# State outputs in 64-column halves, and decay tables made by ScalarE, in a two-block kernel on one core

**Trace summary.** The page is one execution under the profiler, slowest core; times in us unless marked ns, Lnnn a source line. Parts: engine busy times, 40 slices in busy tenths (PEclk is TensorE's granted clock), DMA queues, the critical chain, the costliest instruction groups (busy, mean ns, idle before and its releaser), DMA issues.

```text
span 1424.7 us, 23295 instructions
## 1 busy us (share of the span) xinstructions
PE 1394.7 (98%) x9058; PEld 1284.1 (90%) x9058; DVE 1020.5 (72%) x1836; ACT 521.8 (37%) x953; POOL 268.9 (19%) x235
## 2 busy tenths in 40 slices
PE   7999999999999999999999999999999999999998
PEld 6788889999999999999999997888889978888886
DVE  5566747989788887544444447888789897778887
ACT  5545464311344331000000006444457585644444
POOL 1000036344254445332333310000000000000000
PEclk9999999999999999999999999999999999999999
DMA  6545444699899999999999995555544333465552
GB/s 236 178 148 177 169 149 171 205 412 401 352 368 382 374 357 397 416 416 418 416 416 417 416 413 183 199 186 180 177 170 167 119 115 115 156 209 189 189 193 89
DMA packets 67198, 371.90 MB, mean 261 GB/s; under 512 B 7970, under 2 KB 8482, under 8 KB 34867
## 3 DMA queue, kind: packets, MB, share of 16 engines
q1 hardware_dynamic: 37440, 266.45, 50.3%
q0 software_dynamic: 27648, 100.68, 18.0%
q10 hardware_dynamic: 2034, 3.76, 0.7%
HBM read 369.81 MB, written 1.05 MB: 260 GB/s over the span
## 4 chain that ended last, share of the span: by engine, by line
PE 73%; DVE 14%; ACT 6%; DMA 4%; issue 3%; POOL 0%; DVEq 0%; SPq 0%; ACTq 0%; POOLq 0%
PE ps L754 26%; PE ps L1062 18%; PE ps L787 11%; PE ps L1013 9%; PE ps L789 5%; DMA raw<-in_experts 3%; ACT xt_plain L1547 3%; DVE wlo L569 2%; DVE hi_plain L2107 2%; DVE xt_plain L2221 2%; DVE lo_plain L2107 2%; DVE arena L2210 1%; DVE XT L1917 1%; PE ps L786 1%; DVE arena L2532 1%
## 5 line engine op out<-in xcount | busy, mean ns | idle before, releaser
L1013 PE MATMUL ps<-arena,raw 128*128 128x160 f32 x2048 | 284.6, 300 | 3.8 <-DMA raw<-in_experts 2.7
L1013 PEld LDWEIGHTS ps<-arena,raw 128*128 128x128 f32 x2048 | 279.2, 190 | 6.5 <-ACT arena L1521 2.7
L1062 PE MATMUL ps<-arena,raw 128*128 (+1 forms) x2048 | 279.2, 299 | 0.5 <-DMA raw<-in_experts 0.5
L1062 PEld LDWEIGHTS ps<-arena,raw 128*128 128x128 f32 x2048 | 278.3, 190 | 1.2 <-issue 1.2
L787 PE MATMUL ps<-XT,whi 128*128 128x512 f32 x704 | 249.6, 399 | 1.2 <-DVE wlo L569 1.0
L552 ACT ACTIVATE whi<-raw 128x1024 fp32r<-128x1024 f32 x152 | 159.7, 1060 | 228.4 <-PE ps L754 108.8
L569 DVE TENSOR_TENSOR wlo<-raw,whi 128x1024 fp32r<-128x1024 f32 x138 | 167.1, 1220 | 67.1 <-ACT whi L552 66.2
L754 PE MATMUL ps<-whi,XT 128*128 128x512 f32 x592 | 184.8, 393 | 3.3 <-DVE XT L1917 1.5
L789 PE MATMUL ps<-XT,wlo 128*128 128x256 f32 x616 | 172.8, 281 | 0.0
L1641 ACT ACTIVATE whi<-raw 128x1024 fp32r<-128x1024 f32 x96 | 101.9, 1062 | 155.8 <-PE ps L787 101.6
L787 PEld LDWEIGHTS ps<-XT,whi 128*128 128x128 f32 x704 | 129.4, 188 | 28.4 <-DVE wlo L569 2.1
(11 more groups left out here) (312 smaller groups left out, 1855.8 us busy)
## 6 DMA issues: line engine op xcount, KB each, us to landing
raw<-in_experts SPq DMA_DIRECT2D x128, 1024.0 KB, 8.0
raw<-in_panels SPq DMA_DIRECT2D x58, 1024.0 KB, 4.9
raw<-in_ffa SPq DMA_DIRECT2D x33, 1024.0 KB, 4.9
raw<-in_ffb SPq DMA_DIRECT2D x33, 1024.0 KB, 4.8
arena<-in_row_post ACTq DMA_DIRECT2D x4, 512.0 KB, 5.0
X<-in_x SPq DMA_DIRECT2D x2, 512.0 KB, 5.8
hi_plain<-in_peer_u,arena POOLq DMA_INDIRECT x48, 9.2
lo_plain<-in_peer_u,arena POOLq DMA_INDIRECT x48, 9.5
```

Source lines behind the costliest of these rows:

```text
L1013: last = pe.matmul(out[:, 0:TD], w[:, k], XF[:, k, :], start=k == 0, stop=k == NK - 1)
L1062: last = pe.matmul(t_bank("ffa", k // 2)[:, at:at + TD], w[:, P * k:P * k + P], G[:, c, :], start=False, stop=False, skip_group_check=True)
```

**Timings so far.**

| | us |
|---|---|
| median of 3 runs | 1424.74 |
| lowest and highest | 1423.51, 1426.53 |
| the profiled execution | 1426.47 |
| its span, first to last instruction | 1424.7 |
| TensorE busy in it | 1394.7 |
| VectorE busy | 1020.5 |
| ScalarE busy | 521.8 |
| GpSimd busy | 268.9 |

**Reference program.**

```python
# GLA: every token of a chunk of 64 queries the state after its chunk
def step(state, inp):
    dec, kv, qq = inp
    state = dec[..., None] * state + kv
    out = jnp.einsum('bchk,bhkv->bchv', qq, state)
    return state, out

# SSM: chunks of 128 tokens, 16 heads
def segsum(a):
    t = a.shape[-1]
    rep = jnp.broadcast_to(a[..., :, None], a.shape + (t,))
    rep = jnp.where(jnp.tril(jnp.ones((t, t), dtype=bool), -1), rep, 0.0)
    ss = jnp.cumsum(rep, axis=-2)
    return jnp.where(jnp.tril(jnp.ones((t, t), dtype=bool)), ss, -jnp.inf)
...
a_cs = jnp.cumsum(a, axis=-1)
decay = jnp.exp(segsum(a))
cb = jnp.einsum('bclgn,bcsgn->bgcls', cm, bm)
y_diag = jnp.einsum('bgjcls,bcsgjp->bclgjp', cb[:, :, None] * decay, x)
```

**Modification.** The GLA state outputs of the two chunks of a half are written into the two halves of the rows of one bank (results `o0`, `o1` in place of `oe0`, `oo0`, `oe1`, `oo1`): the stationary side is 64 tokens of the queries instead of 128, and VectorE copies a whole bank at once. With two names less in the rotation, all later results that rotate move by two banks.

The decays are computed with the triangle [k > s] stationary (`after_gt`, a float32r copy of MGT made by ScalarE) and with a[k] times [k <= l] moving, 512 float32r columns for four heads, in two products that add up in the bank: one with a rounded to float32r (ADH) and one with what is left (ADL). These tables, 2 for each chunk and 16 heads in each, are made by ScalarE, one scaled copy of MLE for each head: those of chunk 0 in four groups behind a Silu of the convolution, those of chunk 1 in four groups behind each copy to token order. VectorE's tables go; it rounds the steps and forms the rest ahead of `ad_ready`.

```diff
-_use(*[(n, "dve") for n in ("oe0", "oo0", "oe1", "oo1")])
+_use(("o0", "dve"), ("o1", "dve"))
...
-        TA = [TA0, Cut(at_aout)(SSM_H, P)]
+        at_z = 2048 + XC * (T + CONVW - 1) + XC * T
+        TA = [[rounded(SSM_H * P, at) for at in ats]
+              for ats in ((at_ta0, at_z), (at_aout, at_aout - 6144 + 3072))]
...
             for tt in range(NT):
-                for j, name in enumerate((f"oe{tt}", f"oo{tt}")):
-                    claim(pe, name)
-                    for h in range(GLA_H):
-                        last = pe.matmul(bank(name)[:, P * h:P * h + P], QT[:, h, P * tt:P * tt + P],
-                                         ST[:, 2 * tt + j, h, :],
-                                         start=True, stop=True)
-                    last.then_inc(main_done, 1)
+                claim(pe, f"o{tt}")
+                for h in range(GLA_H):
+                    for j in range(2):
+                        t = P * tt + CH * j
+                        last = pe.matmul(bank(f"o{tt}")[CH * j:CH * j + CH, P * h:P * h + P], QT[:, h, t:t + CH],
+                                         ST[:, 2 * tt + j, h, :], start=True, stop=True)
+                last.then_inc(main_done, 1)
...
                 for q in range(4):
                     claim(pe, f"ss{4 * c + q}")
-                    for j in range(4):
-                        last = pe.matmul(bank(f"ss{4 * c + q}")[:, P * j:P * j + P], TA[c][:, 4 * q + j, :], MLE,
-                                         start=True, stop=True)
+                    for n, part in enumerate(TA[c]):
+                        last = pe.matmul(bank(f"ss{4 * c + q}"), after_gt, part[:, 512 * q:512 * q + 512],
+                                         start=n == 0, stop=n == 1)
                     last.then_inc(main_done, 1)
...
+            def step_tables(c, heads):
+
+                act.wait_ge(pool_const2, 9)
+                act.wait_ge(ad_ready, 1)
+                if c == 0 and heads[0] == 0:
+                    act.activation(after_gt, MGT, ACT.Copy)
+                for h in heads:
+                    for part, steps in zip(TA[c], (ADH, ADL)):
+                        last = act.activation(part[:, P * h:P * h + P], MLE, ACT.Copy, scale=steps[:, c, h:h + 1])
+                if heads[-1] == SSM_H - 1:
+                    last.then_inc(ta_ready, 1)
+
             conv_first(1)
             for j in range(2, 6):
                 conv_first(j)
                 conv_act(j - 2)
+                step_tables(0, range(4 * j - 8, 4 * j - 4))
             conv_act(4)
             split_to(S_AQ + 3)
             conv_act(5)
             for j in range(4):
                 to_tokens(j)
+                step_tables(1, range(4 * j, 4 * j + 4))
...
             for tt in range(NT):
-                for j, name in enumerate((f"oe{tt}", f"oo{tt}")):
-                    b = take(name)
-                    rows = slice(CH * j, CH * j + CH)
-                    read_done(dve.tensor_copy(O[rows, tt, :], b[rows, :]))
+                b = take(f"o{tt}")
+                read_done(dve.tensor_copy(O[:, tt, :], b))
...
-            ins.then_inc(ad_ready, 1)
+            link(ins)
+            link(dve.tensor_copy(adh, AD.rearrange("p t h -> p (t h)")))
+            dve.tensor_tensor(ADL, AD, ADH, ALU.subtract).then_inc(ad_ready, 1)
...
-            for c in range(2):
-                split_to(S_AQ + 2 + c)
-                dve.tensor_tensor(TA[c], MGT.unsqueeze(1).broadcast_to([P, SSM_H, P]),
-                                  AD[:, c, :].unsqueeze(2).broadcast_to([P, SSM_H, P]), ALU.mult).then_inc(ta_ready, 1)
+            split_to(S_AQ + 3)
```

More of the change, by code:

```diff
@@ L284, in program @@
         lo_plain = nc.alloc_sbuf_tensor_at("lo_plain", [P, NBUF, PART], f32, offset=weights_at + 4 * NBUF * PART)
+        arena_at = nc.sbuf_base
         arena = sb("arena", [P, P * T])
+        ROUND_AT = 8224
+        arena_r = nc.alloc_sbuf_tensor_at("arena_r", [P, P * T - ROUND_AT], f32r, offset=arena_at + 4 * ROUND_AT)
         X = sb("X", [P, NT, D])
@@ L405, in program @@
         SSTATE = cut(2, 512)
+        at_ta0 = cut.at
         TA0 = cut(SSM_H, P)
@@ L408, in program, with rounded @@
         DTT = cut(T)
+        ADL = cut(NT, SSM_H)
+        def rounded(n, at=None):
+            at = cut.at if at is None else at
+            cut.at = max(cut.at, at + n)
+            return arena_r[:, at - ROUND_AT:at - ROUND_AT + n]
+        adh = rounded(NT * SSM_H)
+        ADH = adh.bitcast(f32).rearrange("p (t h) -> p t h", t=NT)
+        after_gt = rounded(P)
         prf = PR.rearrange("p a b c -> p (a b c)")
@@ L2006, in _ @@
             split_to(28)
-            after("oo1")
+            after("o1")
             link(dve.tensor_tensor(OSQ, O, O, ALU.mult))
```

**Effect.** The kernel now needs 0.94% more time.

The changed kernel takes **1438.67 us** (median of 4 runs, 1436.91 to 1441.71). Beside it the kernel before takes 1425.38 us (4 runs, 1423.51 to 1426.53). The ratio is 1.0094, with a 95% interval of 1.0083 to 1.0106: slower by 0.9%. The profiled execution took 1438.8 us, of which 1437.1 are the span; before they were 1426.47 and 1424.7. The forecast was 1436.3 us, between 1431.5 and 1441.5.

A forecast was written before the change was run, and what follows sets the result against it. TensorE was taken to work almost without a gap, with VectorE full and ScalarE 9.3 us free. 3.0 + 3.7 + 7.1 + 0.5 - 1.74, less 0.95, gave +11.6 us: 1436.3 us, range 1431.5 to 1441.5.

The forecast's parts named there:

- state outputs: TensorE's 32 state-output instructions with half the stationary columns start every 0.082 instead of 0.111 us; 0.95 us saved.
- rival 3: TensorE's clock falls to half in pauses ahead of the first decays' last bank; 1438.7 us for one slow part, chance 0.30.
- round 1: First convolution round: ScalarE's copies ahead of the rounding make TensorE start at 1090.98 instead of 1087.99; +3.0 us.
- rounds 2 to 4: Later convolution rounds take 6.8 us against the 5.76 TensorE needs, with 1.6 us in the last; +3.7 us.
- transposes to the ak parts: Second-half tables between copies to token order delay the first decays on ScalarE; 15.2 us instead of 8.1, +7.1.
- ak parts: Stage before the second decays: late VectorE delivers the third part 0.6 us after TensorE wants it; +0.5 us.
- second decays: On TensorE's path, 8 products of 512 columns take 1.83 instead of 3.57 us; -1.74 us.
- scores: Where VectorE takes over after the attention products: all terms arrive as a delay of +11.6 us, carried whole behind it.
- The loop: Convolution start, Silu, copies, rounding, low part and rows over ScalarE, VectorE and TensorE close a round of 6.8 us.
- Even if every free moment were used: Bound on ScalarE: 19.2 us of copies against 9.3 us free, so the first decay exponentials end 9.9 us later.
- Rival 2: Copies partly hidden on ScalarE: perfect packing gives +7.7 us, 1432.4; slightly cheaper copies give 1434.1; chance 0.22.
- The wait for the third ak part: Ahead of the second decays, TensorE waits for VectorE's late delivery of that part; +0.5 us.

The follow-up runs named there:

- experiment 3: Changed kernel with each group of first-half table copies behind the rounding of the next two parts instead of ahead; 1431.8 us, ratio 1.0042 to the kernel before.
- experiment 8: Changed kernel, all 65 copies on ScalarE: first half's behind roundings, second half's one group before token-order copies, three in ak pauses; 1424.42 us, ratio 0.9992 to before.
- experiment 2: Kernel before with only the 64-column state outputs, four heads of one half ahead of the other half's four; one execution, 1424.97 us.
- experiment 4: Changed kernel with unused filler products on TensorE in its three pauses ahead of the last bank of first decays; 1436.77 us, ratio 1.0077 to the kernel before.
- experiment 7: Changed kernel with fourteen filler products in TensorE's 3.49 us pause in the convolution, nothing else; 1437.63 us, ratio 1.0093 to the kernel before.
- experiment 6: Changed kernel without the tables' low parts (half the copies), plus filler products in TensorE's pauses; 1427.43 us, ratio 1.0012 to the kernel before.
- experiment 10: Changed kernel with VectorE making chunk 0's tables, ScalarE chunk 1's in regrouped heads, third ak low part ahead of skip products; 1423.1 us, ratio 0.9981 to before.
- experiment 5: Changed kernel without the tables' low parts, so half the copies, both products reading the high one; 1428.54 us, ratio 1.0022 to the kernel before.

**Why the prediction was right, step by step.**

The sign, the place and the mechanism were those of the forecast; the time is 2.4 us over it. Of these, 0.7 us are in the profiled executions (1438.1 forecast, 1438.8 measured). The rest comes from the step to the median: the prediction took off the 1.7 us by which the old kernel's profiled execution lay above its median, and the new one's lies 0.1 above.

Part of the closeness is luck. The state outputs gave 0.7 us more than forecast and the clock took up to 1.8 that the sum did not have, so two errors partly cancel. That the measured 1438.67 is the price that rival 3 had for one slow part (1438.7) is luck as well: its place and its size were others. Each step against the trace, in us:

| step | forecast | measured |
|---|---|---|
| state outputs | -0.95 | -1.67 |
| round 1 (1087.99 to 1089.30, and the states' gain) | +3.0 | +2.97 |
| rounds 2 to 4, up to the transposes | +3.7 | +3.6 |
| transposes to the ak parts (8.1 before) | +7.1 | +8.5 |
| ak parts (11.61 before, 12.63 now) | +0.5 | +1.0 |
| second decays (3.57 before, 1.86 now) | -1.74 | -1.71 |
| scores | +11.6 | +12.8 |

- **The loop** was right to a tenth: 6.80 us from rows to rows, copies 0.29 us apart. Reading it as a loop over three engines, with durations from the earlier trace rows, was what made the number; the busy shares say nothing of it, and experiment 3 shows that the order around the rounding alone decides 4.6 of the convolution's 6.6 us.
- **"Even if every free moment were used, the first decay exponentials would end 9.9 us later."** This bound was too high for a placed version. It counted the free time of ScalarE only up to the first decays and held all 65 copies to it. Experiment 8 puts 24 of the second half's 32 copies into the pauses of the ak parts behind it, and pays 0.6 us. Rival 2 of the prediction, priced at 1432.4 by the same bound, had no such version in view.
- **The state outputs** were mis-sized. I took L930's 0.082 us a product, and it was 0.055, just under the bound of 0.06. L930 has 64 contraction rows and 128 columns; the new products have 64 columns. The row was the nearest in the trace and not alike in what counts. The Trainium skill (TensorE: Matmul & The Clock Gate, LDWEIGHTS) has the load's time by columns, and by it the prediction put the saving nearer to 1.65 us. The trace agrees with that for the sum, 1.67; but with the halves one after the other (experiment 2) it is 0.074 us and 32 x 0.037 = 1.2, so the load's columns are not all of it. The prediction also held L930 against that rule. The loads' own entries don't bear it out: the profile gives them 0.188 us with 64 rows (L930), 0.192 with 128 (L940) and 0.137 with 64 columns (L958), in either order of the halves. The length of an entry is not what it costs in a row, so this is a hint only. What L930 shows is that products with fewer rows start closer together, and the runs don't say why.
- **Rival 3, the clock**, came true in part: it fell ahead of the first decays, and the last bank, the `cb` products and the start of the ak parts ran at 0.50. The pauses ahead of it were 2.15, 2.25 and 2.35 us, where the prediction had 2.4 to 4.2. The forecast had it cost 2.9 us for one slow part less 0.5 of cover; experiment 4 measured 1.8 for everything. It is the term that the forecast lacked: by TensorE's starts, 1.1 of it stand in the step to the ak parts and 0.7 in the ak parts.
- The prediction saw only one place for the fall. There was a second, behind the 3.49 us wait in round 1. It cost nothing in this kernel (experiment 7), since the round's end was ScalarE's.
- **The wait for the third ak part**: forecast 0.5 us. By TensorE's starts the second decays began 11.69 us after the first ak part before, 12.12 with a full clock (experiment 4) and 12.81 in the changed kernel: 0.4 for the wait, and the rest is the clock's.
- What stays open: why the first rows begin up to 2.9 us apart in executions of kernels that are alike up to there, and why the clock stays down for 3 us after one fall (experiment 4) and for 7 after the same fall in the changed kernel. Both are as large as the differences of experiments 4, 6 and 10, so these rest on the stretch and not on the time.

**What to carry to other kernels.**

An engine with a third of its time free is no place for work until the queue is read: ask what stands behind each new instruction on that engine, and walk the loop that it closes with the durations of the trace. With the same 65 copies the stretch is 14.4 us longer than before in the places of the change and 0.6 in the places of experiment 8. A wait that a change opens on TensorE can cost more than itself: the clock may fall to half for some us after it. That costs time only where TensorE ends last.

**What the runs showed of the hardware.**

- A product with 64 stationary columns and 128 moving ones (two float32 passes) starts every 0.055 us a pass when neighbours write the two halves of a bank's rows in turn (changed kernel), 0.074 when they write the same half (experiment 2), and 0.111 with 128 columns (kernel before).
- The granted clock was seen to fall to 1.2 GHz after waits of 2.33 us (experiment 5) and 3.49 us (changed kernel) under otherwise steady work, and to stand at it until 1091 where the work had resumed at 1087.3, and until 1094.8 where it had resumed at 1089.3. In experiment 4, with the same wait of 3.49 us, the work resumed at 1086.9 and the clock was back at 1091.4. With 2.17 and 3.29 us of fillers in these waits it stayed at 2.4 GHz. A wait of 1.6 us (experiment 8) went by without a fall, but in experiment 5 it fell at 1115.0 behind a stretch of short transposes with no wait over 1.08 us.
- A scaled copy of 128 columns costs ScalarE 0.293 us from start to start, an unscaled one 0.20, a Silu of 512 columns 0.52 and a rounding of 1024 columns 0.94 to 0.95. The three without a scale lie on a line of 0.1 us and 0.83 ns a column (an estimate), and the scale adds 0.09, so some 0.2 us of each scaled copy do not depend on the columns. So a table of 16 heads x 128 columns is dear on it (16 x 0.293 = 4.7 us), while VectorE makes one, 2048 columns, in one instruction of 2.29 us.
